# Cumulative sums ahead of the next pair's scores in a stick-breaking attention layer

**Trace summary.** The page is one execution under the profiler, slowest core; times in us unless marked ns, Lnnn a source line. Parts: engine busy times, 40 slices in busy tenths (PEclk is TensorE's granted clock), DMA queues, the critical chain, the costliest instruction groups (busy, mean ns, idle before and its releaser), DMA issues.

```text
span 1526.7 us, 30019 instructions
## 1 busy us (share of the span) xinstructions
PE 1509.5 (99%) x10152; PEld 1303.8 (85%) x10152; DVE 1273.5 (83%) x2435; ACT 878.7 (58%) x1407; POOL 231.5 (15%) x100
## 2 busy tenths in 40 slices
PE   9899999999999999999999999999999999999999
PEld 9788888889888888998998888888888888878887
DVE  8978888845788888786898985999999999998887
ACT  7965444568753445765766666555555444455653
POOL 1010000125100001000779746200000000000000
PEclk9999999999999999999999999999999999999999
DMA  6145665553466665444546566555555555565563
GB/s 232 46 153 171 194 191 187 179 166 111 154 209 194 191 189 178 154 128 166 156 159 193 177 191 197 179 176 176 169 177 166 171 173 177 169 232 185 187 217 114
DMA packets 72502, 264.69 MB, mean 173 GB/s; under 512 B 8048, under 2 KB 8304, under 8 KB 72048
## 3 DMA queue, kind: packets, MB, share of 16 engines
q1 hardware_dynamic: 69696, 253.63, 52.3%
q10 hardware_dynamic: 2736, 10.11, 1.7%
HBM read 262.66 MB, written 1.05 MB: 173 GB/s over the span
## 4 chain that ended last, share of the span: by engine, by line
PE 84%; DVE 10%; ACT 3%; issue 2%; POOL 1%; DMA 1%; DVEq 0%; ACTq 0%; SPq 0%; POOLq 0%
PE ps L806 32%; PE ps L654 21%; PE ps L664 11%; DVE arena L2054 3%; PE ps L622 2%; PE ps L626 2%; PE ps L623 2%; PE ps L1317 2%; PE ps L720 1%; DVE w_lo L2054 1%; PE ps L1386 1%; PE ps L1388 1%; PE ps L1387 1%; ACT w_hi L1439 1%; PE ps L1414 1%
## 5 line engine op out<-in xcount | busy, mean ns | idle before, releaser
L1439 ACT ACTIVATE w_hi<-ring 128x1024 fp32r<-128x1024 f32 x474 | 499.3, 1057 | 340.5 <-PE ps L806 183.7
L2054 DVE TENSOR_TENSOR w_lo<-ring,w_hi 128x1024 fp32r<-128x1024 f32 x383 | 466.2, 1219 | 54.8 <-ACT w_hi L1439 49.0
L654 PE MATMUL ps<-tokens_r,w_hi 128*128 128x512 f32 x1696 | 428.2, 394 | 2.5 <-DVE arena L2054 1.3
L654 PEld LDWEIGHTS ps<-tokens_r,w_hi 128*128 128x128 f32 x1696 | 305.8, 188 | 59.8 <-DVE arena L2054 2.3
L3066 POOL TENSOR_TENSOR w_lo<-ring,w_hi 128x1024 fp32r<-128x1024 f32 x92 | 224.4, 2450 | 728.5 <-DVE w_lo L2054 387.9
L806 PE MATMUL ps<-w_hi,halves_hi 128*128 128x512 f32 x632 | 250.2, 396 | 1.0 <-DVE halves_lo L2054 0.8
L806 PE MATMUL ps<-w_hi,halves_lo 128*128 128x512 f32 x632 | 247.0, 391 | 0.0
L664 PEld LDWEIGHTS ps<-tokens_r,w_lo 128*128 128x128 f32 x1696 | 223.9, 188 | 19.1 <-DVE w_lo L2054 0.7
L664 PE MATMUL ps<-tokens_r,w_lo 128*128 128x256 f32 x1696 | 227.5, 276 | 0.1
L806 PE MATMUL ps<-w_lo,halves_hi 128*128 128x512 f32 x632 | 170.4, 390 | 0.0
L2054 DVE TENSOR_TENSOR arena<-arena 128x256 f32<-128x256 f32 (+6 forms) x273 | 145.8, 548 | 8.7 <-ACT arena L1650 2.1
(11 more groups left out here) (382 smaller groups left out, 1993.1 us busy)
## 6 DMA issues: line engine op xcount, KB each, us to landing
ring<-in_strips SPq DMA_DIRECT2D x475, 512.0 KB, 3.5
arena<-in_pairs ACTq DMA_DIRECT2D x14, 512.0 KB, 5.1
const<-in_const SPq DMA_DIRECT2D x1, 1384.0 KB, 11.1
x_s<-in_x SPq DMA_DIRECT2D x2, 512.0 KB, 4.3
arena<-in_rel ACTq DMA_DIRECT2D x1, 1024.0 KB, 4.7
arena<-in_keys ACTq DMA_DIRECT2D x1, 1024.0 KB, 5.6
out<-x_s SPq DMA_DIRECT2D x4, 256.0 KB, 2.1
arena<-in_ssm_bc SPq DMA_DIRECT2D x1, 512.0 KB, 7.5
```

The costliest lines, as they stand in the source:

```text
L654: mm = pe.matmul(bank, w[0][:, c * P:(c + 1) * P], hT[:, c].rearrange("p s t -> p (s t)"), start=c == 0, stop=False, skip_group_check=True)
L1439: sc.activation(w_hi[:, n % RING, :], ring[:, n % RING, :], ACT.Copy).then_inc(high_ready, 1)
L2054: return ve.tensor_tensor(o, a, b, op)
```

**Old kernel.**

| what | value |
|---|---|
| median of three runs | 1529.42 us |
| the profiled execution, its time | 1528.48 us |
| its span | 1526.7 us |
| PE busy | 1509.5 us, 99% of the span |
| PEld busy (weight loads) | 1303.8 us, 85% |
| DVE (VectorE) busy | 1273.5 us, 83% |
| ACT (ScalarE) busy | 878.7 us, 58% |
| POOL (GpSimd) busy | 231.5 us, 15% |
| TensorE clock granted | 1.0 of full speed |

**Computes.**

```python
def block(args):                      # q_blk: 128 queries; all 256 keys
    z = jnp.einsum('bhqd,bhkd->bhqk', q_blk, kt).astype(jnp.float32) * scale
    mask = kpos[None, :] < qpos[:, None]
    log_keep = jnp.where(mask, jax.nn.log_sigmoid(-z), 0.0)
    log_survive = lax.cumsum(log_keep, axis=3, reverse=True) - log_keep
    weights = jnp.where(mask, jnp.exp(jax.nn.log_sigmoid(z) + log_survive), 0.0)
    return jnp.einsum('bhqk,bhkd->bhqd', weights.astype(vt.dtype), vt)
```

**Modification.** In `cum`, the product with `neg_ones` of both heads of the pair now stands first and waits only for `sp_high`, which VectorE raises when it has written the high part (and so after the masked softplus that this product reads). The triangular products of both heads follow, behind the wait for `sp_low`. In the rounds of j = 2 to 7 the sums of pair j-1 now stand ahead of the scores of pair j. The calls of `cum(0)` before `z(1)`, and of `cum(7)`, stay where they were.

```diff
                 def cum(j):
 
+                    pe.wait_ge(sp_high, j + 1)
+                    for h in (2 * j, 2 * j + 1):
+                        pe.matmul(ps[:, z_bank(h), P:T], k("neg_ones"), o_sp[:, h % 4, T:3 * P],
+                                  start=False, stop=False, skip_group_check=True)
                     if j == 0:
                         pe.wait_ge(tri_ready, 1)
                     pe.wait_ge(sp_low, j + 1)
                     for h in (2 * j, 2 * j + 1):
-                        b = z_bank(h)
                         for part in (o_sp_hi, o_sp_lo):
-                            pe.matmul(ps[:, b, 0:3 * P], o_tri[:, :], part[:, h % 2, :], start=False, stop=False,
-                                      skip_group_check=True)
-                        mm = pe.matmul(ps[:, b, P:T], k("neg_ones"), o_sp[:, h % 4, T:3 * P],
-                                       start=False, stop=True, skip_group_check=True)
+                            mm = pe.matmul(ps[:, z_bank(h), 0:3 * P], o_tri[:, :], part[:, h % 2, :], start=False,
+                                           stop=part is o_sp_lo, skip_group_check=True)
                     mm.then_inc(cum_done, 1)
...
                     proj_fm(("odd", "q", j))
                     proj_fm(("odd", "k", j))
                     ov(j - 2)
+                    cum(j - 1)
                     z(j)
-                    cum(j - 1)
                 out_rows(1, "odd", range(2))
                 ov(6)
                 cum(7)
```

**Predicted.** A chain from the scores through ScalarE and VectorE, almost balanced with TensorE, was taken to bound the round; 1.5 + 0.5 - 1.2 gives 0.8 us lost, late handovers perhaps 0.4 more: 1530.6 us, range 1529.0 to 1532.2.

**After the run.** The kernel needs nearly the same time, 0.16% more.

The changed kernel took 1532.51 us, the median of 20 runs (1531.43 to 1536.43); the kernel before took 1529.66 us beside it (20 runs, 1528.76 to 1536.95). The ratio is 1.0016, with a 95% interval of 1.0009 to 1.0024: slower by about 2.4 us (the medians as they stand are 2.85 us apart).

A forecast was written before the change was run, and what follows sets the result against it.

The forecast's parts named there:

- within 0.2%: Whole kernel: its time stays within 0.2% of before, chance 0.87, against 0.03 for faster and 0.10 for slower.
- What bounds the layer: Third layer's loop from pair 3: a chain through three engines sets the 8.87 us round; TensorE idles only 0.36 us.
- The evacuation hides: VectorE's evacuation before the scores: hidden behind the cumulative sums, worth at most 0.36 us in each of six rounds, 2.2 us.
- The round was forecast at 8.9 to 9.1 us: Later rounds of the third layer: both loops give 8.9 to 9.1 us, losing 0.1 us in most, about 0.5 in all.
- the loop over the weights: Second loop: weights ready 7.01 us after the scores began, TensorE there at 6.7 and waiting 0.3 us for them.
- 0.8 us for the four triangular products: Link from low part to scores: four products take 0.72 us plus about 0.1 start-up, adding 0.1 us a round.
- The first round: Scores of pair 2: wait for pair 1's low part and 0.8 us of products, starting at 345.7, 1.5 us later.
- The 1.2 us back at the end: Output projection: starts right behind the last scores, 1.2 us less behind them than before.
- late handovers: End of the layer: late handovers may add some 0.4 us.
- The way to the other side: ScalarE's and VectorE's handovers have more slack; round falls to TensorE's 8.51 us, six rounds give back 2.2 us, 1527.2 us.

**Why the prediction was right in its sense and short in its size.**

The kernel became slower by about 2.4 us (1.0016, interval 1.0009 to 1.0024), where 1.2 us more was forecast. The forecast was 1530.6 us with a range up to 1532.2, from a time before of 1529.42. The ratio puts the changed kernel at 1531.9 on that scale, inside the range but near its end; the measured median as it stands, 1532.51 beside 1529.66 for the kernel before, is 0.3 us above the range's end. Likewise "within 0.2%", given a chance of 0.87, holds for the ratio and not for the whole interval.

The main cause: the triangular products, which need the low part of the softplus, now stand ahead of the next pair's scores, and those scores start the work of ScalarE and VectorE that the whole round waits for. The round of the loop rose from 8.87 to 9.20 us. With the scores put between the two kinds of product, so that the triangular ones stood behind them, the round was 8.87 us again and the time 1.0001 of before.

- **What bounds the layer** was read rightly: not TensorE's work, though it is busy for 99% of the span, but a chain from the scores through ScalarE and VectorE and back, with 0.36 us of idle TensorE a round. The Trainium skill, page "Perfetto Trace Analysis", section "Identifying Performance Opportunities", says to optimize the engine with the highest occupancy first (judging TensorE by its arithmetic and its weight loads, not by its matmul busy share), and then to look at the gaps on it and at what blocks it there. The second step fits this trace: what ends the gap of 0.36 us is VectorE's evacuation, the chain's last link. Merely filling the gap gained nothing: with the 32-bit products moved into it the round stayed 8.87 us.
- **The evacuation hides** behind the sums, as forecast: the 2.0 us of waits for it are gone. The wait was also worth less than the 0.36 us a round that the forecast took from the weight loads' row: before the change the scores started 0.51 us behind the start of the second half of the value products in the steady rounds, and 0.32 us behind it in the first, where they waited for nothing, so their start was held back by 0.19 us. And it was one link of a chain, and in the changed kernel another link took its place. With the 32-bit products alone ahead of the scores the evacuation ended 0.06 us before the scores started and the round stayed 8.87 us.
- **The round was forecast at 8.9 to 9.1 us, a loss of 0.1 us in most rounds and 0.5 in all; it was 9.20 us, and pairs 2 to 7 lost 1.66 us.** This is the term that failed. The prediction saw the loop over the weights, from the scores through ScalarE's exponential to the values and back to the scores: the weights ready about 7 us after the scores, and TensorE there earlier and waiting 0.3 us (it waited 0.27). It did not add up what follows that wait before the next scores: values 0.80, 32-bit products 0.47, triangular products 0.88, in all 2.15 us, and 7.05 + 2.15 is 9.20. It also had 0.8 us for the four triangular products, which take 0.70 us by the chain in steady flow but 0.88 from their start to the start of the scores.
- **Two loops, not one, are longer than before**: the one over the weights, and the one from the scores over VectorE's low part and the triangular products back to the scores. With the 32-bit products moved behind the scores the loop over the weights had slack (TensorE was through with the values and then stood 0.16 to 0.27 us waiting for the low part), and the round was still 9.09 us: the low part ready 8.20 us after the scores, plus 0.89 of triangular products. So of the 0.33 us lost in a round, about 0.22 come from the triangular products behind the wait for the low part, and the last 0.11 from the loop over the weights.
- **The first round** was forecast to lose 1.5 us, since the scores of pair 2 now wait for the low part of pair 1 and for the triangular products, and lost 1.68. The mechanism was right: the low part was ready at 344.94, the triangular products started at 344.99, and the scores 0.89 us later at 345.88. With pair 2 left in the old order the additional pair's sums only moved ahead of pair 3, whose round was 10.01 us; 0.87 us were saved of the 2.92 at the output projection.
- **The 1.2 us back at the end were mostly not to be had.** The projection follows the last scores directly now, but starts 1.79 us behind the start of those scores instead of 2.21: 0.42 us back. It waits 0.86 us for VectorE, which after the evacuation of pair 7 still makes the remainder of a weight strip (1.13 us) and splits the first mixed rows. In the changed kernel, and in the four variants in which the projection waited, it starts 10.98 to 11.00 us after the scores of pair 6, whatever stands behind those: VectorE's work that follows from them sets its start, and not the last scores. An allowance of 0.4 us for late handovers covered half of this.
- **The new form of the sums is no cost.** Alone, with the scores still ahead of the sums, it took 0.9999 of before. It softens the change: the new order with the old form took 1.0029 of before, with a round of 9.55 us, since then 1.36 us of products wait for the low part instead of 0.88.
- **The sum:** 1.68 + 1.66 - 0.42 is 2.92 us at the start of the projection, against a forecast 1.5 + 0.5 - 1.2 + 0.4 = 1.2. The measured difference, 1.4 to 3.7 us by the interval, holds the trace's figure. All three terms were off to the same side, and the allowance of 0.4 us made up for only a part of it.
- **The way to the other side** (the round falls to TensorE's own work, 8.51 us) didn't occur in any run; the shortest round of all is 8.86 us. By the 0.19 us above, TensorE's own work before was nearer 8.68 us.

ScalarE's part of the chain contains two changes of its table in each round, 1.28 us each, of which the one ahead of the last exponential lies in the loop over the weights and the other in both loops. The Trainium skill, page "ScalarE: Activation LUTs", section "What ACT_TABLE_LOAD costs", gives 1283 ns for the load, with which the trace agrees (1283 ns in each of eight), and further 1380 ns of drain, with which it doesn't: the load starts 0.02 us after the end of the activation before it (366.96, 366.98), and the next activation 0.01 us after the load's end (368.26, 368.27). No run here took these loads away. None moved the exponential of the weights within ScalarE's order either: ahead of the Ln it would leave the loop over the weights, but lengthen the loop over the low part by its own 0.85 us, by its row in the trace.

**What to carry to other kernels.**

Where one operation starts a long chain through other engines and the chain comes back to the same engine in the next round, put it as early in that engine's order as its own inputs allow; only work whose inputs are there before its own, like the 32-bit products here, may stand ahead of it, and only as much as is done before the last of its own inputs is there (in the first round, where the scores' inputs were there already, the 32-bit products made them 0.62 us later). When an order is swapped, write down every loop that passes through the moved work, and sum each from start to start, including what stands behind a new wait, and not the wait alone. The first and the last round of a swap need a sum of their own: a credit at the end counts only if the next stage isn't held by something else.

**What the runs showed of the hardware.**

Four triangular products took 0.70 us by the chain in steady flow, but 0.88 to 0.89 us from the start of the first to the start of the scores behind them, both behind a wait (32-bit products behind the scores) and without one. Where a projection followed them in place of the scores (the new form alone), it was 0.79 us, 372.14 to 372.93. In the changed kernel TensorE's weight loads also stood idle for 0.17 us ahead of the 32-bit products and 0.25 us ahead of the scores, with nothing that the profile names as the releaser:

```profile
372.13 0.52 PEld L1109 LDWEIGHTS ps<-arena,const 128*128 128x128 f32 x4 [0.17 <-issue]
...
373.48 0.31 PEld L1098 LDWEIGHTS ps<-arena 64*128 64x128 f32 x4 [0.25 <-issue]
```

What this idle time is stays open.
